# Attention's row maxima: the bias added on VectorE, inside the instruction that takes the maximum

**Trace summary.** How to read it: one execution, slowest core, us unless ns; L and a number is a source line. 1 busy time by engine, 2 the same in 40 slices (tenths; PEclk the granted TensorE clock), 3 DMA queues, 4 the chain that set the end, 5 groups by cost and what they waited for, 6 DMA issues and landing times. The chain is left out here.

```text
span 3648.1 us, 44194 instructions
## 1 busy us (share of the span) xinstructions
PE 3272.8 (90%) x16394; PEld 2740.2 (75%) x16394; DVE 1613.4 (44%) x2983; ACT 1202.3 (33%) x2477; POOL 145.0 (4%) x183
## 2 busy tenths in 40 slices
PE   8997574877989999999899657999998899999999
PEld 6886574666878888888788556887877778888887
DVE  3132775545423232323542066887886423232323
ACT  4233342434212121212442155665665222121211
POOL 0000000000000000000000121111110000000000
PEclk9998786989999999999999678999999999999999
DMA  4344002232022212111363603212111022222212
GB/s 139 108 110 119 18 6 62 57 71 67 12 70 68 65 61 72 64 58 52 87 179 91 119 4 68 54 40 46 45 26 53 5 71 73 61 64 65 71 55 93
DMA packets 264523, 241.54 MB, mean 66 GB/s; under 512 B 41432, under 2 KB 203224, under 8 KB 264312
## 3 DMA queue, kind: packets, MB, share of 16 engines
q1 hardware_dynamic: 264312, 238.73, 24.2%
HBM read 193.52 MB, written 45.15 MB: 65 GB/s over the span
## 5 line engine op out<-in xcount | busy, mean ns | idle before, releaser
L404 PE MATMUL ffn_acc<-m_hi,ffn_w_hi 128*128 128x512 f32 x1408 | 435.8, 391 | 18.7 <-DVE ffn_w_lo L485 18.7
L404 PE MATMUL ffn_acc<-m_lo,ffn_w_hi 128*128 128x512 f32 x1408 | 434.9, 390 | 0.0
L404 PE MATMUL ffn_acc<-m_hi,ffn_w_lo 128*128 128x512 f32 x1408 | 434.7, 390 | 0.0
L485 DVE TENSOR_TENSOR ffn_w_lo<-ffn_raw,ffn_w_hi 128x1024 fp32r<-128x1024 f32 x88 | 107.9, 1226 | 737.7 <-ACT ffn_w_hi L444 737.7
L444 ACT ACTIVATE ffn_w_hi<-ffn_raw 128x1024 fp32r<-128x1024 f32 x88 | 93.3, 1060 | 750.2 <-PE ffn_acc L404 737.0
L1722 ACT ACTIVATE at_pr<-at_ps_s 128x512 f32<-128x512 f32 x480 | 224.2, 467 | 329.7 <-PE at_ps_s L1655 327.4
L1130 PE MATMUL in_acc<-in_w_hi,in_hT_hi 128*128 128x512 f32 (+1 forms) x832 | 329.5, 396 | 1.4 <-DVE in_w_lo L1261 1.4
L1132 PE MATMUL in_acc<-in_w_hi,in_hT_lo 128*128 128x512 f32 (+1 forms) x832 | 323.9, 389 | 0.0
L1131 PE MATMUL in_acc<-in_w_lo,in_hT_hi 128*128 128x512 f32 (+1 forms) x832 | 323.4, 389 | 0.0
L1812 DVE TENSOR_TENSOR at_p_lo<-at_pr,at_p_hi 128x512 fp32r<-128x512 f32 x480 | 272.5, 585 | 111.0 <-ACT at_p_hi L1729 110.5
L404 PEld LDWEIGHTS ffn_acc<-m_hi,ffn_w_hi 128*128 128x128 f32 x1408 | 265.5, 189 | 74.5 <-DVE ffn_w_lo L485 19.5
(11 more groups left out here) (304 smaller groups left out, 5717.8 us busy)
## 6 DMA issues: line engine op xcount, KB each, us to landing
ffn_d_raw<-in_ffn_w_down SPq DMA_DIRECT2D x176, 256.0 KB, 2.8
ffn_raw<-in_ffn_w_gate SPq DMA_DIRECT2D x44, 512.0 KB
ffn_raw<-in_ffn_w_up SPq DMA_DIRECT2D x44, 512.0 KB
in_raw<-in_hy_w_in SPq DMA_DIRECT2D x56, 256.0 KB
proj<-in_nat SPq DMA_DIRECT2D x40, 256.0 KB
in_raw<-in_nsa_w_in SPq DMA_DIRECT2D x40, 256.0 KB
at_qa<-q1T_hi SPq DMA_DIRECT2D x16, 264.0 KB
x_sb<-in_x SPq DMA_DIRECT2D x8, 512.0 KB, 6.0
```

What stands on the lines that cost most here:

```text
L404: ins = nc.tensor.matmul(acc[:, m, half, :].rearrange("p (t c) -> p t c", c=P), w[:, m, k, :], h[:, half * S:(half + 1) * S, k, :], start= ...
```

**Timings so far.**

- median of three runs: 3653.8 us
- profiled execution: 3649.84 us
- span of its trace: 3648.1 us
- TensorE matmuls busy: 3272.8 us (90%)
- TensorE weight loads busy: 2740.2 us (75%)
- VectorE busy: 1613.4 us (44%)
- ScalarE busy: 1202.3 us (33%)
- first-pass matmuls of `at0` start: 635.8 to 862.9 us
- last first-pass matmul of `at1` starts: 2774.4 us

**Task.**

```python
# layer 0: three dilated patterns, joined by the softmax of their log-sum-exps
s = (jnp.einsum('bhrnqd,bhrnkd->bhrnqk', q_blk, k_band) * dh ** -0.5
     - slopes[:, None, None, None, None] * (j * dilation).astype(jnp.float32))
s = jnp.where(valid, s, -jnp.inf)
m = jnp.max(s, axis=-1, keepdims=True)
e = jnp.exp(s - m)
...
# layer 1: sliding window of 512 keys (the selected blocks are masked by their own rule)
dist = qpos[:, None] - kpos[None, :]
valid = (dist >= 0) & (dist < WIN) & (kpos[None, :] >= 0)
s = (jnp.einsum('bgjqd,bgkd->bgjqk', qb, kb) * scale
     - slopes[None, :, :, None, None] * dist.astype(f32))
s = jnp.where(valid, s, -jnp.inf)
return jnp.einsum('bgjqk,bgkd->bgjqd', jax.nn.softmax(s, axis=-1), vb)
```

**Change tried.** In the first pass TensorE multiplies only queries by keys. Where a piece has a biased block, VectorE adds the bias rows over the whole width of the piece, takes the maximum in the same instruction, and writes the sums to a buffer `spent` that nothing reads; two such buffers alternate, with a wait on VectorE's own semaphore of two pieces ago. Where a piece has no biased block it is reduced as before. Each piece has a `nop` on VectorE that is kept apart from the instruction behind it. The second pass is unchanged.

```diff
+        spent = st.sb("spent", [P, 2, W])
...
-                parts = [(qa[:, hh, i * P:(i + 1) * P], kc[:, s, j * P:(j + w) * P], 0, w)]
-                for pos, n in branches[br].runs([i - j - x for x in range(w)]):
-                    at = SEQ - (i - j - pos + 1) * P
-                    parts.append((ident_r[:], branches[br].rows[:, at:at + n * P], pos, n))
-                for x, (lhsT, rhs, pos, n) in enumerate(parts):
-                    ins = nc.tensor.matmul(ps_m[:, m % 2, pos * P:(pos + n) * P], lhsT, rhs, start=x == 0,
-                                           stop=x == len(parts) - 1, skip_group_check=True)
-                ins.then_inc(m_done, 1)
+                nc.tensor.matmul(ps_m[:, m % 2, 0:w * P], qa[:, hh, i * P:(i + 1) * P], kc[:, s, j * P:(j + w) * P])\
+                    .then_inc(m_done, 1)
...
             def maximum(it, m):
-                u, x, _, w, half = pieces[m]
+                u, x, j, w, half = pieces[m]
+                _, _, br, strip = units[u]
+                far = strip * S + x - j
+                if not cold(it, m, 2):
+                    dve.wait_ge(piece_done, it * M + m - 1)
                 dve.wait_ge(m_done, it * M + m + 1)
-                ins = nc.vector.tensor_reduce(top[:, u, half, x:x + 1], ps_m[:, m % 2, 0:w * P], AX.X, ALU.max)
-                ins.then_inc(piece_done, 1)
+                dve.nop(nofuse=True)
+                if branches[br].runs([far - y for y in range(w)]):
+                    rows = branches[br].rows[:, SEQ - (far + 1) * P:SEQ - (far + 1 - w) * P]
+                    nc.vector.tensor_tensor_reduce(spent[:, m % 2, 0:w * P], ps_m[:, m % 2, 0:w * P], rows.bitcast(F32), 1.0, 2 * NEG,
+                                                   ALU.add, ALU.max, top[:, u, half, x:x + 1]).then_inc(piece_done, 1)
+                else:
+                    nc.vector.tensor_reduce(top[:, u, half, x:x + 1], ps_m[:, m % 2, 0:w * P], AX.X, ALU.max).then_inc(piece_done, 1)
```

**After the run.** Change in run time: -0.44%.

The kernel takes 3635.0 us (median of 13 runs, 3629.07 to 3643.64) against 3651.83 us before on the same chip (13 runs, 3644.16 to 3656.07). The ratio is 0.9956, with a 95% interval of 0.9947 to 0.9964: faster by about 17 us by the medians, where 45 us were forecast, and above the middle of the range.

What follows compares the result with a forecast made beforehand. TensorE was taken to set the pace in both attention stages, with VectorE taking over in the second after the change; about 25 us from the first stage and 20 from the second make 45 us less, 3609 us, range 3572 to 3655.

Steps and rivals of the forecast that it cites:

- 104 us to be removable: First-pass mask products on TensorE: about 71 us in the second attention stage, about 33 us in the first.
- wrote off 59 us of them: Expected to show: only about 20 of 71 us in the second stage and 25 of 33 us in the first.
- TensorE's 113.4 busy us of 120: Second stage, 2400 to 2520 us: TensorE taken as the limit, at clock 0.99, with VectorE at 96.0 us.
- 25 of 33 us there: First stage: VectorE has room, busy 76.4 of 160 us, so about 25 of the 33 us should show.
- the waits for query loads: First stage: these waits stay, while about 25 of the 33 us should show.
- the fused instruction for no slower than the reduction: VectorE: fused add and maximum streams at about the rate of a 512-column reduction, 0.687 us.
- an estimated 0.2 us per piece, 64 us: Second stage, VectorE: nop, accumulator write-out and second SBUF operand cost 0.2 us on each of 320 of 384 pieces.
- VectorE to set the pace: Second stage: VectorE's load rises to about 525 us, above TensorE's about 545 less 71, with imperfect overlap.
- 20 us forecast: Second stage: expected to give back about 20 us of the 71 us of mask products.
- The way to a slower kernel: Fused instruction at half rate adds 0.5 us per piece, 160 us against 115 idle: about 3675 us; slower 0.16.

Runs made afterwards that it cites:

- the five others: The kernel after (3635.0 us) and four variants: no first-pass mask (3625.6), products kept plus fused work (3662.32), memset without fusion (3635.61), change in first stage alone (3636.13).
- the four kernels: Products on TensorE with plain reduction (before, 3651.83 us), fused on VectorE without products (after, 3635.0), neither (3625.6), both (3662.32).

**Why the prediction was right in direction and wrong in size.**

The forecast was 3609 us, 45 us faster, with a range of 3572 to 3655. The kernel became 17 us faster, at 3635.0 us: the direction and the range held, the size was nearly three times too large. Two errors partly cancelled: it took 104 us to be removable where the runs show 22, and it wrote off 59 us of them where about 9 were lost to VectorE.

**The main cause: the price of the mask products.** The forecast multiplied the number of products by their recorded durations, 320 x 0.223 us = 71 us in the second attention stage and about 33 us in the first (the records there add up to 37), and took these 104 us for TensorE time that could go. With every mask left out of the first pass on both engines, so that VectorE pays nothing, the two stages became shorter by only 11.7 and 10.0 us, and the kernel took 3625.6 us, 25 us less than before. So the whole prize was about a quarter of what was priced. The trace of the kernel before had shown most of it: a 128-column mask product is recorded with 0.22 us, but the next matmul starts 0.06 us behind it, since recorded matmul durations overlap. By the distances of starts the second stage's products are 320 x 0.06 = 19 us. The 48 widest products of the first stage are followed by the next start after a median of 0.23 us, the 48 narrower ones after 0.16 to 0.17 us, about 19 us in all, and not after their recorded 0.395 and about 0.33 us.

The Trainium skill's page "Perfetto Trace Analysis", section "Identifying the Most-Contended Engine", says that matmul busy time is a poor measure of how near TensorE is to its limit, because matmuls are pipelined. By that rule, TensorE's 113.4 busy us of 120 did not say how near it was to its limit; the trace agrees, since with every mask product away, 320 of the stage's 3592 matmuls, it was still busy for 109.5 of 120.

**Part of even that turned into waits.** By the distances of starts about 19 us could go in each stage; 11.7 and 10.0 us went. In 360 us of the second stage, TensorE's weight loads for the first pass waited for VectorE's maxima 15.6 us before and 22.1 us with no mask on either engine: there are two banks for the scores, and a TensorE with less to do comes back to them sooner than VectorE has emptied them. The first stage shows the same in 640 to 870 us, 1.5 us before and 9.1 us with no mask. The forecast had expected 25 of 33 us there; the change gave 9.7, and the waits for query loads were 33.8 us before and after, as it had said.

**VectorE gives back most of the second stage's gain, but not by being filled up.** The forecast took the fused instruction for no slower than the reduction: right, 688 against 687 ns over 512 columns. It added an estimated 0.2 us per piece, 64 us, and expected VectorE to set the pace with a load of about 525 us. This step failed: VectorE's busy time over the stage rose only from 474.7 to 480.7 us, of 591.5. The accumulator read is recorded with 82 ns, but the next instruction starts at the same moment. Yet the added work lengthened the stage by 9.1 us (591.5 us with it, 582.4 without). With plain reductions, no mask products, and only a memset of 59 ns and the wait and nop in place of the added work, the kernel took 3635.61 us and the second stage 591.2 us, the same as the change. So the small additions are the cost, not the fused addition. The traces show them as a later start: where VectorE stood idle for a piece, the plain reduction started 0.037 us behind TensorE's last matmul, and the fused instruction, behind its wait and nop, 0.146 us. TensorE then waits for the maximum in a fixed order, so the delay counts even on an engine with idle time; by 119 such pieces an estimate of it is 12.0 us, against the 9.1 measured. The granted clock explains little of the 9.1 us: over the stage it was 0.98 with this work and without, and the time below full clock, added up over short stretches, is 14.6 us with it and 13.0 without. The second stage kept 2.6 us of the 20 us forecast: 11.7 from the products, less 9.1.

**Which stage carries the gain: missed.** The forecast gave the two stages about the same share, 25 and 20 us. With the change in the first stage alone the kernel took 3636.13 us, against 3635.0 for the change; the first stage took 243.2 us and the second 594.3 us, as long as before.

**The way to a slower kernel** named in the forecast, a fused instruction at half rate, did not come: 688 ns. With the fused work added and the products kept, the kernel was slower by only 0.34%, 3662.32 us.

What stays open: the two stages account for 12.3 of the 17.5 us between the traces. The rest lies in stages that the change does not touch. They take 2801.4 us in the one trace of the kernel before and 2793.1 to 2797.8 us in the five others, least of all in the kernel that keeps the products and adds the fused work. So this part does not come from taking the products away; what the five share is the added buffer `spent`, and whether that or the scatter of single executions is the reason was not tried.

**What to carry to other kernels.**

Do not price a matmul that you take away by its recorded duration; the distance between its start and the next one's is nearer, and still an upper bound here. At 128 columns the two were 0.22 and 0.06 us, and 320 products gave back 0.037 us each, since part of the freed time turned into waits. An engine shown as 94% busy said little about what each product cost. When work moves from TensorE to VectorE, look not only at VectorE's load but at how soon it starts behind TensorE: about 0.1 us more ahead of the pieces for which it stood idle, 119 of 384, cost about 9 us on an engine that was busy for only four fifths of the time, because TensorE waits for each piece in order.

**What the hardware showed that was not expected.**

An addition of an SBUF operand to a PSUM bank joined with a maximum ran as fast as the plain reduction of that bank: 688 and 687 ns at 512 columns, 283 ns for both at 128 columns. Its result comes out by an instruction of its own, recorded with 82 ns, and the next instruction starts together with that read. The Trainium skill's page "VectorE: DVE Perf Modes", section "Two Vector instructions with no wait between them", says that an operation that also writes out its accumulator is two instructions; the trace agrees, with 206 accumulator reads for 206 fused instructions in 360 us.

With a wait and a nop ahead of it, a VectorE instruction that stood waiting for TensorE started 0.093 us (plain reduction) to 0.146 us (fused) behind the end of the last matmul, and 0.037 us without them.

Costs on two engines that wait for each other in a fixed order were nearly additive in the second stage: the products cost 11.7 us without VectorE's added work and 13.7 with it, although neither engine's wait was all gone in any of the four kernels. In the first stage they were not: VectorE's work cost 0.3 us without the products and 4.6 with them.
